# Two hybrid diffusion layers: first modulation vectors and narrow logits by column-tiled fp32 products

## The edit

Three things change.

1. **Mods 0 and 1** are made by `rows_`, in plain fp32, from 8 units that hold 2048 neighbouring columns of `w_ada` each (8 KB on a partition). Those of layer 0 stand at the start. Those of layer 1 stand in the recurrence of layer 0, which gets 24 units where it had 16 (6 a round, steps 1 to 6); nothing of it is left at the start of layer 1. Each of the four vector halves now stands on its own quarter of the partitions (`mod[32q:32q+2, 0, 0:512]`), so that the bias needs one instruction for all, and its high part is kept in `mod_lo[:, 0, 512:1024]`.
2. **Gate and router logits** are made by `narrow`: the narrow weights are stationary (32 columns, four tiles of the array side by side, one for each of four chunks k), the 256 tokens of `hT` are moving. DVE copies the four partial sums out, and `fold` adds and transposes them, by two products a time with a constant matrix. For the router, `wr` is first repeated to 32 columns in `condW`.
3. **Small transfers** are issued in another order: for layer 1 the small weights of the layer come in layer 0 (behind attention), and the biases of mods 2 to 5 come behind the first norm.

The core of the diff:

```diff
-        U_ADA, U_PROJ, U_ADB, U_OUT, U_FF, U_EXP = 8, 30, 16, 12, 3 * FF_STEPS, 6 * FB
+        U_ADA, U_PROJ, U_ADB, U_OUT, U_FF, U_EXP = KC, 30, (3 * KC, 2 * KC), 12, 3 * FF_STEPS, 6 * FB
...
@@ sync: the units
-                for j in range(U_ADA // 2):
-                    for h in range(2):
-                        rows(u_ada[l] + 2 * j + h, wa, 4 * h, 512 * j)
+                if l == 0:
+                    for k in range(KC):
+                        load(k, wa[0][k, :, 0:2 * D])
...
+                for k in range(U_ADB[l] - 2 * KC):
+                    load(u_adb[l] + 2 * KC + k, wa[1][k, :, 0:2 * D])
@@ scalar
-                if l:
-                    act.wait_ge(res_v.sem, res_v.at("x", l - 1, 1))
...
-                ocd.inc(AC(condR[0].rearrange("p k (o c) -> p k o c", c=2), cT, ACT.Copy), "hi")
-                for j in range(U_ADA):
-                    high(act, u_ada[l] + j)
+                if l:
+                    for n in range(WRING):
+                        high(act, up + n)
+                ss_(l, 0, lambda g: xt[:, g, :], x_there)
+                if l == 0:
+                    first_high(0)
+                    for n in range(WRING):
+                        high(act, up + n)
@@ tensor
+            def rows_(u, k):
+                wait_in(pe, u)
+                for m in range(4):
+                    ins = mm(ps[32 * m:32 * m + 32, 7, :], condW[:, k], unit(u)[:, 512 * m:512 * m + 512],
+                             start=(k == 0), stop=(k == KC - 1), tile_position=(0, 32 * m))
+                ins.then_inc(unit_lo, 1)
+
+            def narrow(bank, w):
+                for a in range(2):
+                    for x in range(2):
+                        for j in range(4):
+                            k = 4 * a + j
+                            ins = mm(ps[32 * j:32 * j + 32, bank, 0:G * P], w(k), hT[:, x, k, :].bitcast(F32),
+                                     start=(a + x == 0), stop=(a + x == 2), tile_position=(0, 32 * j))
+                return ins
+
+            def fold(bank, c0, n, src):
+                for g in range(G):
+                    ins = mm(ps[:, bank, c0 + n * g:c0 + n * (g + 1)], src[:, g * P:(g + 1) * P], con[:, K_FOLD:K_FOLD + n],
+                             start=True, stop=True)
                 return ins
...
-                for j in range(U_ADA // 2):
-                    for h in range(2):
-                        prod(u_ada[l] + 2 * j + h, 0, ...)
+                if l == 0:
+                    pe.wait_ge(init_v.sem, init_v.at("condW"))
+                    for k in range(KC):
+                        rows_(k, k)
                 pe.wait_ge(mdl_v.sem, mdl_v.at("l", l, 0))
...
-                for g in range(G):
-                    for k in range(KC):
-                        for x in range(2):
-                            ins = mm(ps[:, 0, 32 * g:32 * g + 32], hT[:, x, k, g * P:(g + 1) * P].bitcast(F32), wba[:, k, :],
-                                     start=(k + x == 0), stop=(k == KC - 1 and x == 1))
-                oga.inc(ins, "ba")
-                oga.inc(tr(ps[:, 0, P:P + TAPS * QKV_CH], cwr[0:TAPS * QKV_CH, :], TAPS * QKV_CH), "cw")
+                oga.inc(tr(ps[:, 1, 0:TAPS * QKV_CH], cwr[0:TAPS * QKV_CH, :], TAPS * QKV_CH), "cw")
+                oga.inc(narrow(0, lambda k: wba[:, k, :]), "bp")
...
-                        if v < 5:
-                            rows_(i, v - 1)
+                        if v <= U_ADB[l] // 4:
+                            other_rows(U_ADB[l] // 4 * i + v - 1)
...
+                    pe.wait_ge(wid_v.sem, wid_v.at("wr"))
+                    ort.inc(narrow(0, lambda k: condW[:, k]), "lp")
+                    pe.wait_ge(rt_v.sem, rt_v.at("lp"))
+                    ort.inc(fold(1, 32, NEXP, lgp), "lg")
@@ vector
+                def first_rows(l, gain):
+                    dve.wait_ge(s_mod, 16 * MOD_DMAS[l])
+                    oad.inc(TT(mod[:, 0, 0:512], ps[:, 7, :], mod[:, 0, 0:512], ALU.add), "row")
+                    own(ada_v, "row", l)
+                    for n in range(2):
+                        m = mod[64 + 32 * n:66 + 32 * n, 0, 0:512]
+                        oad.inc(STT(m, m, 1.0, gain[32:34, 512 * n:512 * n + 512], ALU.add, ALU.mult), "mod")
...
+                def logits_in():
+                    dve.wait_ge(gat_p.sem, gat_p.at("cw", l))
+                    oga.inc(CP(cw[:, 0:TAPS * QKV_CH], ps[:, 1, 0:TAPS * QKV_CH]), "cw")
+                    dve.wait_ge(gat_p.sem, gat_p.at("bp", l))
+                    oga.inc(CP(bap, ps[:, 0, 0:G * P]), "bp")
...
-                dve.wait_ge(s_gain, 16 * 3 * (l + 1))
+                dve.wait_ge(s_gain, 16 * GAIN_DMAS[l])
+                if l == 0:
+                    wait_lo(dve, u_adb[0] + U_ADB[0] - 1)
+                    first_rows(1, ngh)
```

224 lines of the change are left out of this document (116 added, 108 removed).

## What the kernel has to compute

```python
mod = silu(cond) @ w_ada[l] + b_ada[l]           # cond: one vector of 1024 per group; w_ada: 1024 x 6144
sh1, sc1, gt1, sh2, sc2, gt2 = split(mod, 6)
h = rmsnorm(x, gn[0]) * (1 + sc1) + sh1          # first norm: needs mod 0 and 1
q, k, v, qkv_b, z, b, a, gates = split(h @ w_in[l])   # b, a: 32 columns, the "gate logits"
...                                              # attention and a gated delta recurrence, 2 directions
x = x + gt1 * rmsnorm(y, gn[1])
h = rmsnorm(x, gn[2]) * (1 + sc2) + sh2
f = swiglu(h)                 # layer 0: dense
f = experts(h, top2(h @ w_router))               # layer 1: 8 columns of "router logits", 8 experts
x = x + gt2 * rmsnorm(f, gn[3])
```

## Baseline

| what | value |
|---|---|
| median of 3 runs | 2457.33 us (2453.11 to 2460.07) |
| the profiled execution's own time | 2460.77 us |
| span of its trace | 2459.0 us |
| PE busy | 2215.7 us, 90% |
| DVE busy | 1638.9 us, 67% |
| ACT busy | 1230.6 us, 50% |
| POOL busy | 180.2 us, 7% |
| moved by DMA | 537.97 MB, mean 219 GB/s |

### Profiler output for the unedited kernel

One profiled execution on the slowest core, in us unless ns is written; L12 is line 12 of the kernel. 1 busy time (PEld: TensorE's weight loads), 2 busy tenths in 40 slices (PEclk: granted clock), 3 DMA queues, 4 the chain that ended last, 5 costly groups with the idle time before them and its releaser, 6 DMA issues.

```text
span 2459.0 us, 31409 instructions
## 1 busy us (share of the span) xinstructions
PE 2215.7 (90%) x11796; PEld 1861.2 (76%) x11796; DVE 1638.9 (67%) x1701; ACT 1230.6 (50%) x1318; POOL 180.2 (7%) x221
## 2 busy tenths in 40 slices
PE   6999897779997999899696999999899999999994
PEld 5988786669995998687575777878687877778782
DVE  6667455554446577455544878878787878788783
ACT  4443333533434444333522666767566666666671
POOL 1021222000001021222100000000000000000000
PEclk9999998989998899899796999999999999999997
DMA  7545342325555345434140999989898998999891
GB/s 252 163 156 188 101 144 79 115 95 171 171 188 180 122 155 170 134 113 146 56 155 4 349 332 325 358 318 340 297 341 312 340 326 308 327 326 355 319 356 64
DMA packets 260574, 537.97 MB, mean 219 GB/s; under 512 B 9420, under 2 KB 56588, under 8 KB 260420
## 3 DMA queue, kind: packets, MB, share of 16 engines
q1 hardware_dynamic: 256740, 526.10, 61.4%
q0 software_dynamic: 3680, 9.80, 1.3%
HBM read 532.19 MB, written 3.67 MB: 218 GB/s over the span
## 4 chain that ended last, share of the span: by engine, by line
PE 39%; issue 6%; DVE 3%; ACT 2%; DMA 2%; POOL 0%; DVEq 0%; ACTq 0%; POOLq 0%; SPq 0%
PE ps L1028 22%; PE ps L1031 11%; ACT wsp L428 2%; DVE wsp L433 2%; PE ps L1435 1%; PE ps L1010 1%; PE ps L1446 1%; DMA ring<-in_w_e_down 1%; DMA ring<-in_w_e_up 1%; PE ps L1410 1%; DMA ring<-in_w_e_gate 0%; DVE tok L2012 0%; PE ps L1216 0%; PE ps L1224 0%; PE ps L1226 0%
## 5 line engine op out<-in xcount | busy, mean ns | idle before, releaser
L433 DVE TENSOR_TENSOR wsp<-ring,wsp 128x2048 fp32r<-128x2048 f32 x469 | 1062.6, 2289 | 247.4 <-ACT wsp L428 246.0
L428 ACT ACTIVATE wsp<-ring 128x2048 fp32r<-128x2048 f32 x469 | 891.5, 1915 | 371.7 <-PE ps L1031 211.7
L1028 PE MATMUL ps<-wsp,hT 128*128 128x512 f32 (+1 forms) x3456 | 801.6, 381 | 67.7 <-ACT wsp L428 56.4
L1028 PEld LDWEIGHTS ps<-wsp,hT 128*128 128x128 f32 x3456 | 617.7, 195 | 192.2 <-issue 40.6
L1031 PE MATMUL ps<-wsp,hT 128*128 128x512 f32 (+1 forms) x1728 | 410.5, 371 | 1.4 <-DVE wsp L433 1.1
L1031 PEld LDWEIGHTS ps<-wsp,hT 128*128 128x128 f32 x1728 | 303.6, 190 | 61.2 <-DVE wsp L433 6.4
L1028 PE MATMUL ps<-wsp,fT 128*128 128x512 f32 x1072 | 270.4, 397 | 22.0 <-ACT wsp L428 20.6
L1028 PEld LDWEIGHTS ps<-wsp,fT 128*128 128x128 f32 x1072 | 204.2, 192 | 66.3 <-issue 22.3
L1031 PE MATMUL ps<-wsp,fT 128*128 128x512 f32 x536 | 143.6, 393 | 0.9 <-DVE wsp L433 0.8
L1087 PE MATMUL ps<-hT,wsp 128*128 128x256 f32 x1152 | 142.3, 286 | 0.0
L1087 PEld LDWEIGHTS ps<-hT,wsp 128*128 128x128 f32 x1152 | 141.3, 195 | 0.0
(11 more groups left out here) (276 smaller groups left out, 1945.2 us busy)
## 6 DMA issues: line engine op xcount, KB each, us to landing
ring<-in_w_e_gate SPq DMA_DIRECT2D x112, 1024.0 KB, 7.2
ring<-in_w_e_up SPq DMA_DIRECT2D x112, 1024.0 KB, 7.1
ring<-in_w_e_down SPq DMA_DIRECT2D x112, 1024.0 KB, 6.8
ring<-in_w_in SPq DMA_DIRECT2D x60, 1024.0 KB, 5.4
ring<-in_w_ada SPq DMA_DIRECT2D x48, 1024.0 KB, 5.3
ring<-in_w_ff_gate SPq DMA_DIRECT2D x11, 1024.0 KB, 5.3
ring<-in_w_ff_up SPq DMA_DIRECT2D x11, 1024.0 KB, 5.4
ring<-in_w_ff_down SPq DMA_DIRECT2D x11, 1024.0 KB, 5.5
```

The costliest lines, as they stand in the source:

```text
L428: act.activation(part(u, 0), unit(u), ACT.Copy).then_inc(unit_hi, 1)
L433: dve.tensor_tensor(part(u, 1), unit(u), part(u, 0).bitcast(F32), ALU.subtract).then_inc(unit_lo, 1)
L1028: mm(o, (hi, lo)[x], part(u, 0)[:, c:c + wide], start=(first and x == 0), stop=False)
```

## Forecast, written ahead of the run

The weight stream was taken to limit only the experts, so time saved before them moves them forward whole. Terms summed to -57.6 us: from the earlier median 2457.33 to 2399.7, so 2400, range 2391 to 2411.

## Measured

The kernel now needs 2.9% less time.

The changed kernel takes **2384.51 us** (median of 4 runs, 2383.95 to 2388.86); the kernel before, run beside it, 2455.65 (2453.11 to 2460.07). The ratio is 0.971, 95% interval 0.970 to 0.973: 71 us faster. The forecast was 2400 with a range of 2391 to 2411.

The account below looks back on a forecast made before the run.

Parts of the forecast that it names:

- the slow start of the projections: Behind the gate logits: projections ran slowly for some three microseconds before, expected again, only earlier.
- POOL would be held up ahead of attention: Ahead of attention: POOL waits while DVE runs added back-to-back instructions; +2.0 us, and +0.3 in layer 1.
- Gate logits, layer 0: Layer 0's first projection product stands at 59.1 instead of 68.59; -9.5 us, bounds -8.6 to -10.1.
- Layer 1's modulation and gate logits: Layer 1's start: logits begin at 774.9 instead of 810.57, -35.7 us; narrow at half clock, -8.6.
- Router: Router logits: narrow at half clock, copy and fold take 5.2 us for 13.85; -8.6.
- -10.4 at full clock: Router logits: the larger-gain bound of the -8.6 us term, with the clock at full.
- It costs the same and drops out: Projections behind layer 0's gate logits: their slow start comes again, only earlier, adding nothing to the sum.
- Layer 0's modulation: Layer 0's head: last unit multiplied directly, spreading starts at 40.9 instead of 46.66; -5.5 us, bounds -4 to -7.5.
- a DMA share of 0.95 leaves no more: Layer 0's head: arrival of units sets the pace, limiting the modulation gain; last unit at most 1 us earlier.
- a sign of being wrong: Layer 0's head: the prediction is wrong if units of `w_ada` land over 4 us apart.
- Recurrence of layer 0: Eight more row groups: 4.1 us in step 5, 2.9 in step 6; +7.0, bounds +4.1 to +8.5.
- Ahead of attention: Before attention's first copies on POOL: more DVE work adds +2.0 us (0 to +2.5), in layer 1 +0.3.

Follow-up runs that it names:

- The first trace: The changed kernel, unaltered, in its first profile; the trace spans 2382.9 us.
- b1_narrow_only: The kernel before with only the new form of gate and router logits (narrow, copy, fold), modulation as it was; 2424.61 us, ratio 0.986.
- the second trace: The changed kernel run again unaltered, beside a variant; the trace spans 2386.3 us, measured time 2385.46 us, ratio 0.969.

## Afterwards

### Why the forecast was too high

Two steps failed outright: that the slow start of the projections would come again, and that POOL would be held up ahead of attention. The others were right or mis-sized:

- **Gate logits, layer 0**: -9.5 forecast, -9.9 and -10.1 measured. Right in size, and partly by luck: the split of the first unit ends at 50.65 and `narrow` at 50.70, so both limits stand together, as long as `narrow` takes 1.93. In the five traces in which it takes 3.19 to 3.64 there, it is the limit, and the gain against the trace of before is 8.2 to 8.6.
- **Layer 1's modulation and gate logits**: -44.3 forecast, -45.5. Right in mechanism; the 1.2 us are `narrow` at 1.93 instead of 3.4, since the clock was up before it began.
- **Router**: -8.6 forecast; -9.2 and -10.7. The first trace is the bound "-10.4 at full clock", the second nearly the forecast with `narrow` at half clock.
- **"It costs the same and drops out"**, of the slow start of the projections, is the first of the two steps that failed outright. It doesn't come again. Behind `narrow`, 23 of 26 first units of the thirteen traces with the four-tile form ran their 48 products in 5.98 to 6.02 us, the other three in 6.66 to 6.77. Behind the old form, in all four places, 4 to 6 began in a microsecond for three to four microseconds, and 8 or 9 after. By the table the stretches behind are 1.8 to 3.4 shorter where 0.5 and 0.8 longer was forecast: 2.3 to 2.6 in layer 0 and 2.7 to 4.2 in layer 1. The slow start itself is worth 1.3 of each, and that much reaches the total, since POOL issues the states' transfers 0.8 sooner in spite of `fold`. Most of the rest is no step of the forecast: the states took 8.8 and 9.8 us in the trace of before, 7.2 to 8.7 in those of the changed kernel.
- **Layer 0's modulation**: -5.5 forecast, -7.9. The chain of single steps was sized right: from the last group's start to the spreading product 5.5 us were forecast and 5.6 are seen. What differs is the arrival of the last unit, 2.2 us earlier, where the forecast gave 1 us at most, because "a DMA share of 0.95 leaves no more". As a reason that failed: rows of 8 KB bring the first unit 1.8 to 2.9 sooner at a share near 1 in either form. As a size it is open, since 1.8 of the 2.2 are lateness of the one trace of before: against `b1_narrow_only` the last unit comes 0.4 sooner and the stretch is 6.1 shorter, near the forecast. One pair of units is taken up 4.1 us apart (20.82 and 24.95), which the forecast had named as a sign of being wrong; the last one comes early all the same.
- **Recurrence of layer 0**: +7.0 forecast, +5.2 to +5.5. Step 5 is 1.03 longer as forecast. The group of step 6 was priced 0.7, and (5.4 - 4.1) / 4 = 0.3 are left: mis-sized, it covers more of the waits around it than the 0.34 in the earlier trace rows. Which waits was not followed.
- **Ahead of attention**: +2.0 forecast in layer 0, -0.2 measured (8.3 from the last state output to the first scores, before 8.5); +0.3 in layer 1, -0.1 measured. The step "POOL held up as long as DVE runs such instructions back to back" failed: in the earlier trace rows `pow` and the three gains end together by coincidence. `pow` waits for the one gain instruction that has started before it, 0.9 us, and for no further one. The bias instruction now stands first, so this wait is gone, and the copies start while DVE still has 3 us of gain instructions to go.

The rule of the Trainium skill (SBUF — State Buffer, "two separate sides") that I had weighed there is a lock held for one instruction, by whoever starts first. The traces agree on POOL's side: `pow` runs at once beside the bias instruction (2.93), it waits for a gain that runs already (3.83), and the copies get in between two gains. They differ on DVE's side: the gains that start while `pow` runs take 0.68 and 1.21 to 1.24, and with `pow` moved away 0.68 and 1.22 at the least.

No single term explains the gap. Against the second trace, 15.1 us have to be found: 2.4 in the head, 0.6 in the gate logits, 2.3 and 4.2 in the stretches behind the two `narrow`, 1.8 in the recurrence, 4.3 between it and layer 1, 1.2 at layer 1's start, 0.6 in the router, less 2.4 in the experts. Of the 4.3, 2.2 are the delay ahead of attention that did not come. The other 2.1 lie in layer 0's channel layer, from its first weight product to layer 1's first sum: 206.3 us in the trace of before and in `b1_narrow_only`, 204.2 in both of the changed kernel, but 203.0 to 205.7 in the other kernels with its modulation. No run ties them to an edit. The mistake behind the range was to add terms that were each taken on the careful side, the clock's above all: every error but that of the experts has the same sign, and the range was made as if they would cancel. Its ends were added wrongly besides: the bounds as written come to 2388 and 2408, not to "2390 and 2409"; the time lies below either.
